# Blocks 0 to 2 run every expert as a dense layer, block 3 keeps its gathered rows

## The chip, the cores and the metric

The kernel runs on one NeuronCore of a Trainium2 chip; the other cores of the chip are idle. Its metric is the device time of one execution in microseconds. In what follows PE is TensorE, DVE is VectorE, ACT is ScalarE, POOL is GpSimd and SP is SyncE, which here only issues transfers. HBM is the memory outside the core.

## The reference, cut to what matters

One decoder layer over 512 tokens of width 1024, all in fp32. A mixer (four retention heads and four differential attention heads) comes first, then a LayerNorm, then PEER, a retrieval over 16384 experts each of which is a single neuron, then a second LayerNorm:

```
proj = x @ w_in                                  # 1024 -> 3584
x = layer_norm(alpha * x + mix @ w_out)          # mixer: retention and attention
q = (x @ w_query)                                # 8 heads, 2 halves of 128
s = einsum('thcd,hckd->thck', q, sub_keys)       # 128 keys for each half
top_s, top_i = top_k(s, 16)                      # best 16 of each half
best_s, pos = top_k(sums of pairs, 16)           # best 16 of the 256 pairs
gate = softmax(best_s)                           # expert number = i * 128 + j
h = gelu(einsum('cd,ced->ce', x, expert_u[idx])) # 128 experts per token
y = einsum('ce,ced->cd', gate * h, expert_v[idx])
x = layer_norm(alpha * x + y)
```

So every token uses 128 of the 16384 rows of expert_u and of expert_v, each row 1024 floats (4 KB).

## The kernel before, in words

The 512 tokens are four blocks of 128 (b = 0 to 3). A block's tokens lie on the 128 partitions. The kernel goes through them in two waves, `WAVES = [[0], [1, 2, 3]]`. The first wave takes block 0 alone through the projection, the mixer, the output projection, LayerNorm, the query and the scores; the second wave does this for blocks 1 to 3 with wider moving operands (384 columns). The weights are loaded by SP as tiles of 2 MB and are loaded once for each wave.

The experts are reached by gathers. POOL issues an indirect DMA per expert slot: for block 0 one of 4 KB per partition for the row of u and another for the row of v (line 475), for blocks 1 to 3 one of 8 KB that brings u and v together (line 461, function `pair`). There are 384 of the latter, each 1 MB, into a ring of 18 slots. For each, DVE multiplies the u half with the tokens and sums along the row (line 1095, `pair_dot`), ACT takes the gelu for four at a time (line 1017), DVE multiplies it with the gate (line 1102), ACT writes the result on the diagonal of a 128x128 tile (line 1025), and PE multiplies this diagonal with the v half and adds it up in PSUM (line 512, `add_pairs`: two matmuls of 512 columns per slot). The release of the slot by PE lets POOL issue the next gather. Block 0's rows are worked off between the steps of the second wave's mixer, some by DVE (lines 1073 and 1087), some by PE (line 499).

The choice of the experts is DVE work: `retrieve(b, s)` handles two of the eight heads of one block, and there are 16 of these calls. It needs the scores of that group of heads, which PE makes in `query` (line 791: queries, line 801: scores against the sub-keys) and ACT copies out of PSUM.

Each engine works off its own instruction list in order. The order is written by hand: the projections (`fill_psum`, line 547 for token-major results and line 553 for head-major ones), the retention steps between them (lines 673 and 683), the attention by block and head (`attend`: scores line 699, transposes line 722, sums line 731), the output projection (line 758), and the transposes of the normalised tokens (line 772). On DVE, `normalise` (lines 1145 to 1151) is the LayerNorm; it runs at the end once more for each block after its sums are read from PSUM (line 1164).

One matmul of the program appears as two records in the trace: the lines `fill_psum` issues 160 matmuls of 128x512 from line 547 (5 groups of columns, 4 blocks, 8 slices of the contraction) and the trace has 320 of them; `add_pairs` issues 768 and the trace has 1024 + 512. Transposes (lines 523, 722, 746, 772) have one record each.

## Time and profile before

| | |
|---|---|
| median of 3 runs | 1634.09 us |
| lowest and highest | 1632.53 and 1640.66 us |
| span of the profiled execution | 1614.6 us |
| PE busy in it | 1300.6 us (81%) |
| DVE busy | 1140.6 us (71%) |
| POOL busy | 735.1 us (46%) |
| ACT busy | 270.3 us (17%) |
| moved by DMA | 603.45 MB, mean 374 GB/s |

The span goes from the first to the last instruction in the trace. The profile gives no other time for the profiled execution; the median of the timed runs lies 19.5 us above the span, and what lies around the span (start and end of the program) is taken as these 19.5 us. Busy time of PE counts records that overlap only once. A DMA share near 1 means that the core's 16 DMA engines had packets in flight all the time.

### The profile page before, as it was taken

How to read it: one execution, taken by the hardware profiler on the slowest of the kernel's cores; microseconds unless marked ns; L12 is line 12 of the kernel's file. 1: busy time of each engine (PE TensorE's matmuls, PEld its weight loads, DVE VectorE, ACT ScalarE, POOL GpSimd, SP SyncE). 2: the span in 40 equal slices, each digit the busy share in tenths (PEclk: the TensorE clock that was granted, in tenths of full speed). 3: DMA queues.
4: the chain of work that ended last, by engine and by line, in shares of the span. 5: the costliest groups of instructions: out<-in, count | busy, mean ns of one | idle time of the engine just before them, and what ended most of it. 6: DMA issues, size and time to landing. Idle time of an engine off the chain costs nothing.

```text
span 1614.6 us, 11652 instructions
## 1 busy us (share of the span) xinstructions
PE 1300.6 (81%) x3512; PEld 625.1 (39%) x3512; DVE 1140.6 (71%) x2715; ACT 270.3 (17%) x766; POOL 735.1 (46%) x645
## 2 busy tenths in 40 slices
PE   8979979986879896787878787777777879787886
PEld 5466436533334554333333332333333323333332
DVE  1349999877888869977676768676767686764544
ACT  0100000122222111121212121212121212121111
POOL 0005456677656455553544343544444445343430
PEclk9989999998989998897989888999998898898899
DMA  9948789899889978999999999999999999999992
GB/s 340 390 149 319 306 287 357 349 407 354 283 286 342 353 279 336 421 422 422 422 421 422 421 421 422 421 422 421 422 421 421 421 422 422 422 422 422 421 422 118
DMA packets 125710, 603.45 MB, mean 374 GB/s; under 512 B 12624, under 2 KB 14928, under 8 KB 76368
## 3 DMA queue, kind: packets, MB, share of 16 engines
q0 software_dynamic: 92160, 536.91, 82.4%
q1 hardware_dynamic: 33488, 65.80, 11.1%
q8 instruction: 28, 0.46, 0.1%
q14 instruction: 34, 0.28, 0.0%
HBM read 600.57 MB, written 2.10 MB: 373 GB/s over the span
## 4 chain that ended last, share of the span: by engine, by line
DMA 40%; DVE 24%; PE 22%; POOL 7%; issue 4%; SPq 1%; ACT 1%; DVEq 0%; POOLq 0%
DMA arena<-uv,idx 38%; PE W L512 7%; POOL arena L475 5%; DVE arena L1095 5%; PE ACC L512 4%; PE W L547 2%; PE W L553 2%; PE W L791 2%; DVE xs L1087 2%; DVE arena L1073 2%; DVE cand L1341 1%; DVE cand L1343 1%; DVE sel L1345 1%; PE ACC L499 1%; DMA arena<-peer_w_query 1%
## 5 line engine op out<-in xcount | busy, mean ns | idle before, releaser
L1095 DVE SCALAR_TENSOR_TENSOR arena<-arena,xs 128x1024 f32<-128x1024 f32 x384 | 466.6, 1226 | 294.2 <-DMA arena<-uv,idx 292.4
L461 POOL DMA_INDIRECT arena<-uv,idx x384 | 432.7, 1127 | 527.4 <-PE W L512 305.9
L512 PE MATMUL W<-arena,fdiag 128*128 128x512 f32 x1024 | 504.2, 653 | 143.8 <-ACT fdiag L1025 143.7
L475 POOL DMA_INDIRECT arena<-uv,idx x232 | 272.9, 1176 | 287.6 <-DVE idx L1351 125.8
L512 PEld LDWEIGHTS W<-arena,fdiag 128*128 128x128 f32 x1024 | 210.3, 209 | 437.0 <-issue 256.1
L512 PE MATMUL ACC<-arena,fdiag 128*128 128x512 f32 x512 | 250.5, 651 | 73.6 <-ACT fdiag L1025 73.6
L512 PEld LDWEIGHTS ACC<-arena,fdiag 128*128 128x128 f32 x512 | 105.3, 209 | 218.9 <-issue 129.0
L1025 ACT ACTIVATE fdiag<-ident,gate 128x128 f32<-128x128 f32 x384 | 123.2, 390 | 356.8 <-DVE gate L1102 356.0
L1073 DVE SCALAR_TENSOR_TENSOR arena<-arena,xs 128x1024 f32<-128x1024 f32 x128 | 151.6, 1225 | 22.9 <-DMA arena<-uv,idx 22.2
L547 PE MATMUL W<-arena 128*128 128x512 f32 x320 | 142.5, 601 | 8.5 <-DMA arena<-w_in 7.8
L1087 DVE SCALAR_TENSOR_TENSOR xs<-arena,gate,xs 128x1024 f32<-128x1024 f32 x80 | 102.7, 1284 | 29.6 <-DMA arena<-uv,idx 23.3
L791 PE MATMUL W<-arena 128*128 128x128 f32 (+1 forms) x512 | 116.8, 391 | 3.5 <-DMA arena<-peer_w_query 2.8
L791 PEld LDWEIGHTS W<-arena 128*128 128x128 f32 x512 | 80.6, 200 | 37.8 <-issue 4.5
L1017 ACT ACTIVATE hid<-hid 128x4 f32<-128x4 f32 x96 | 19.7, 205 | 435.5 <-DVE arena L1095 435.5
L547 PEld LDWEIGHTS W<-arena 128*128 128x128 f32 x320 | 60.3, 193 | 79.9 <-issue 76.4
L553 PE MATMUL W<-arena 128*128 128x128 f32 (+1 forms) x256 | 60.9, 397 | 12.8 <-DVE arena L1197 12.0
L553 PEld LDWEIGHTS W<-arena 128*128 128x128 f32 x256 | 39.9, 198 | 31.5 <-issue 16.4
L758 PE MATMUL X<-arena 128*128 128x512 f32 x96 | 48.2, 655 | 0.7 <-ACT arena L960 0.7
L499 PE MATMUL ACC<-arena,fdiag 128*128 128x512 f32 x96 | 46.2, 629 | 2.9 <-ACT fdiag L918 2.7
L1095 DVE DVE_READ_ACCUMULATOR arena<-arena,xs 128x1 f32 x384 | 31.5, 82 | 0.0
L758 PEld LDWEIGHTS X<-arena 128*128 128x128 f32 x96 | 19.4, 211 | 26.0 <-issue 25.0
L985 ACT ACTIVATE arena<-W 128x384 f32<-128x384 f32 (+1 forms) x20 | 10.3, 513 | 108.6 <-PE W L791 108.6
(184 smaller groups left out, 884.1 us busy)
## 6 DMA issues: line engine op xcount, KB each, us to landing
arena<-w_in SPq DMA_DIRECT2D x13, 2048.0 KB, 12.9
arena<-peer_w_query SPq DMA_DIRECT2D x8, 2048.0 KB, 17.0
arena<-uv,idx POOLq DMA_INDIRECT x616, 25.7
arena<-w_out SPq DMA_DIRECT2D x4, 2048.0 KB, 15.8
arena<-w_in SPq DMA_DIRECT2D x4, 512.0 KB, 6.6
out<-xs SPq DMA_DIRECT2D x4, 512.0 KB, 7.9
arena<-xT SPq DMA_DIRECT2D x1, 1536.0 KB, 19.9
xs<-x SPq DMA_DIRECT2D x1, 1536.0 KB, 17.1
```

The source lines that it names most:

```text
L461: pool.indirect_dma_start(out=fused[slot], out_offset=None, in_=uv, in_offset=bass.IndirectOffsetOnAxis(ap=idx[:, E + n:E + n + 1], axis=0 ...
L475: pool.indirect_dma_start(out=ring[r], out_offset=None, in_=rows, in_offset=bass.IndirectOffsetOnAxis(ap=idx[:, e:e + 1], axis=0), element ...
L499: last = nc.tensor.matmul(ACC[:, half * HW:(half + 1) * HW], fdiag[:, i % ND, :], ring[r][:, half * HW:(half + 1) * HW], start=i == 0, sto ...
L512: last = nc.tensor.matmul(sum_of(b)[:, half * HW:(half + 1) * HW], fdiag[:, n % ND, :], fused[n % NS][:, D + half * HW:D + (half + 1) * HW ...
L547: last = nc.tensor.matmul(bank, actT[:, k, part * P:(part + 1) * P], wts[slot][:, k, :], start=(k == 0), stop=(k == KD - 1))
L553: last = nc.tensor.matmul(bank[:, at:at + n_tok], wts[slot][:, k, h * P:(h + 1) * P], actT[:, k, toks], start=(k == 0), stop=(k == KD - 1))
L758: last = nc.tensor.matmul(X_BANKS[half], mixT[:, k, :], wts[slot_of_out(half)][:, k, :], start=(k == 0), stop=(k == KD - 1))
L791: last = nc.tensor.matmul(dst, wts[slot][:, k, i * P:(i + 1) * P], actT[:, k, toks], start=(k == 0), stop=(k == KD - 1))
L1025: nc.scalar.activation(fdiag[:, n % ND, :], ident[:], ACT.Copy, scale=gate[:, E + n:E + n + 1]).then_inc(pair_diag_ready, 1)
L1073: STT(out=ring[r], in0=ring[r], scalar=1.0, in1=xs[:, 0, :], op0=ALU.mult, op1=ALU.mult, accum_out=hid[:, e:e + 1]).then_inc(slot_used[r], 1)
L1087: STT(out=xs[:, 0, :], in0=ring[r], scalar=gate[:, e:e + 1], in1=xs[:, 0, :], op0=ALU.mult, op1=ALU.add).then_inc(slot_used[r], 1)
L1095: STT(out=fused[slot][:, 0:D], in0=fused[slot][:, 0:D], scalar=1.0, in1=xs[:, b, :], op0=ALU.mult, op1=ALU.mult, accum_out=hid[:, E + n:E ...
```

## The change

Blocks 0 to 2 (384 tokens) no longer gather. Every one of the 16384 experts is computed for all of their tokens, as a dense layer of 128 tiles of 128 experts. Tile j of u (`ut`, 512 KB, laid out on the host) is the stationary operand of 8 matmuls of 384 columns (`up`); ACT writes the gelu into one of 28 hidden tiles; DVE multiplies it with the gates of tile j (`gate_tile`); tile j of v is the moving operand of 6 matmuls of 512 columns that add into six banks of PSUM (`down`). The gates are zero where a token did not choose an expert.

The gate matrix (128 x 384 x 128, 25 MB) is built once. For each token DVE makes two 128x128 one-hot tiles, from the chosen i with the gate and from the chosen j; PE multiplies them (`quad`, four tokens at a time, 96 quads); ACT copies the result to a staging tile and spills 32 tokens at a time to HBM (12 spills of 2 MB in runs of 1 KB). It is read back in the dense loop in 16 parts of 1.5 MB.

Block 3 keeps the gathers, 256 of 512 KB each, into a ring of 10 slots; DVE does both the dot product and the weighed sum, at most nine rows in four steps of the dense loop.

The mixer is one pass over all four blocks: w_in and w_out are loaded once, the query weights once per block (16 loads of 2 MB in place of 8), the query matmuls have 128 columns for every block. Retrieval of block 0 lies between the heads of blocks 2 and 3. The special one-step softmax of block 0 goes. Ten `up` tiles come before the quads, one after every sixth quad, the rest of the first 28 after them. The three dense blocks are summed up, normalised and stored after the last `down`.

The core of the diff (PE, ACT and DVE parts of the new stages, and their order):

```diff
-WAVES = [[0], [1, 2, 3]]
...
+ND = 3
+GB = 3
+TOK = ND * P
+NT = P
+LEAD = 28
+NU = 5
+NV = 5
+NR = 10
+GATE_LEAD = 6
+CJ = 8
+NCH = NT // CJ
+QT = 4
+QUADS = TOK // QT
+STAGE = 32
+STAGE_QUADS = STAGE // QT
+STAGES = TOK // STAGE
+FIRST_U = 10
+U_EVERY = 6
...
+W_SLOTS = [0, 1, 2, 3, 0, 1, 2] + [3, 0] + [1 + i % 2 for i in range(4 * NB)]
+NW = 4
...
+BESIDE = {0: [[], [], [], []],
+          1: [[(OUT, 0)], [(OUT, 1)], [], [(TURN, 0)]],
+          2: [[(OUT, 0)], [(OUT, 1)], [(QUERY, 2)], [(TURN, 1)]],
+          3: [[(OUT, 0)], [(OUT, 1)], [(QUERY, 5)], [(TURN, 2)]]}
+AFTER_HEADS = {0: [], 1: [0], 2: [3], 3: [6]}
+AFTER_TURN = {0: [], 1: [1], 2: [4], 3: [7]}
+ROWS = 2 * E
+ROWS_AT = []
+for step in range(NT):
+    ROWS_AT.append(min(ROWS, (9 * (step + 1)) // 4))
...
+            def load_u(j):
+                if j >= NU:
+                    sp.wait_ge(u_done, j - NU + 1)
+                sp.dma_start(u_tiles[j % NU], ut[j].rearrange("p (k n) -> p k n", k=KD)).then_inc(u_landed[j % NU], 16)
+            def load_v(j):
+                if j >= NV:
+                    sp.wait_ge(v_done, j - NV + 1)
+                sp.dma_start(v_tiles[j % NV], vt[j]).then_inc(v_landed[j % NV], 16)
+            def load_g(c):
+                if c >= 2:
+                    sp.wait_ge(gated, CJ * (c - 1))
+                sp.dma_start(g_tiles[c % 2], gs[c]).then_inc(g_landed[c % 2], 16)
...
+            for j in range(NU, LEAD):
+                load_u(j)
+            for i in range(2):
+                sp.wait_ge(spilled[i], 16 * (STAGES // 2))
+            load_g(0)
+            for j in range(NV):
+                load_v(j)
+            load_g(1)
+            for j in range(LEAD, LEAD + NU - 1):
+                load_u(j)
+            for j in range(NT):
+                if j + LEAD + NU - 1 < NT:
+                    load_u(j + LEAD + NU - 1)
+                if j + NV < NT:
+                    load_v(j + NV)
+                if j % CJ == CJ // 2 and j // CJ + 2 < NCH:
+                    load_g(j // CJ + 2)
...
+            def query(q):
+                b, s = divmod(q, 4)
+                slot, count = wslot(WIN + WOUT + q)
+                pe.wait_ge(w_landed[slot], count)
+                if s == 0:
+                    pe.wait_ge(x1_taken, 2 * (b + 1))
+                if q == 0:
+                    pe.wait_ge(keys_landed, 16)
+                else:
+                    pe.wait_ge(query_taken, q)
+                for i in range(4):
+                    for k in range(KD):
+                        last = nc.tensor.matmul(QBANK[:, i * P:(i + 1) * P], wts[slot][:, k, i * P:(i + 1) * P],
+                                                actT[:, k, b * P:(b + 1) * P], start=(k == 0), stop=(k == KD - 1))
+                last.then_inc(query_ready, 1)
+                pe.wait_ge(query_taken, q + 1)
+                if q:
+                    pe.wait_ge(scores_stored, q)
+                for i in range(4):
+                    last = nc.tensor.matmul(SBANK[:, i * P:(i + 1) * P], qq[:, i, :], keys[:, 4 * s + i, :],
+                                            start=True, stop=True)
+                last.then_inc(keys_scored, 1)
...
+            def up(j):
+                pe.wait_ge(u_landed[j % NU], 16 * (j // NU + 1))
+                if j >= 2:
+                    pe.wait_ge(h_ready, j - 1)
+                for k in range(KD):
+                    last = nc.tensor.matmul(W[:, 2 + j % 2, 0:TOK], u_tiles[j % NU][:, k, :], actT[:, k, 0:TOK],
+                                            start=(k == 0), stop=(k == KD - 1))
+                last.then_inc(u_done, 1)
...
+            def quad(q):
+                pe.wait_ge(hots_ready, q + 1)
+                if q >= 2:
+                    pe.wait_ge(quad_taken, q - 1)
+                for t in range(QT):
+                    last = nc.tensor.matmul(W[:, q % 2, t * P:(t + 1) * P], hot_i[q % 2][:, t, :], hot_j[q % 2][:, t, :],
+                                            start=True, stop=True)
+                last.then_inc(quad_ready, 1)
...
+            def down(j):
+                pe.wait_ge(v_landed[j % NV], 16 * (j // NV + 1))
+                pe.wait_ge(gated, j + 1)
+                for b in range(ND):
+                    for half in range(2):
+                        last = nc.tensor.matmul(SUMS[b][:, half * HW:(half + 1) * HW],
+                                                hidden[j % LEAD][:, b * P:(b + 1) * P],
+                                                v_tiles[j % NV][:, half * HW:(half + 1) * HW],
+                                                start=(j == 0), stop=(j == NT - 1))
+                last.then_inc(v_done, 1)
...
+            score(0, 0)
+            for b in range(NB):
+                attend(b)
+                for q in AFTER_HEADS[b]:
+                    query(q)
+                turn_mixed(b)
+                for q in AFTER_TURN[b]:
+                    query(q)
+                if b < NB - 1:
+                    score(b + 1, 0)
             for half in range(2):
-                out_part(3, half, 0, KD)
-            add_rows(BEFORE_QUERY)
-            turn_x1(3, out_banks(0))
-            query(1, WAVES[1])
-            for b in range(1, NB):
-                add_pairs(b)
+                out_half(NB - 1, half)
+            for q in range(8, 12):
+                query(q)
+            turn_x1(NB - 1)
+            for q in range(12, 16):
+                query(q)
+            for j in range(FIRST_U):
+                up(j)
+            for b in range(ND):
+                turn_picks(b)
+            j = FIRST_U
+            for q in range(QUADS):
+                quad(q)
+                if q % U_EVERY == U_EVERY - 1:
+                    up(j)
+                    j += 1
+            for j in range(j, LEAD):
+                up(j)
+            pe.wait_ge(quad_taken, QUADS)
+            pe.wait_ge(picks_taken, ND)
+            pe.wait_ge(scores_stored, 4 * NB)
+            for j in range(NT):
+                down(j)
+                if j + LEAD < NT:
+                    up(j + LEAD)
...
+            def gelu(j):
+                act.wait_ge(u_done, j + 1)
+                if j >= LEAD:
+                    act.wait_ge(v_done, j - LEAD + 1)
+                nc.scalar.activation(hidden[j % LEAD], W[:, 2 + j % 2, 0:TOK], ACT.Gelu).then_inc(h_ready, 1)
...
+            def take_quad(q):
+                n, at = divmod(q, STAGE_QUADS)
+                if at == 0 and n >= 2:
+                    act.wait_ge(spilled[n % 2], 16 * (n // 2))
+                act.wait_ge(quad_ready, q + 1)
+                nc.scalar.activation(stage[n % 2][:, :, at * QT:(at + 1) * QT, :],
+                                     W[:, q % 2, :].rearrange("p (t c j) -> p c t j", t=QT, c=NCH),
+                                     ACT.Copy).then_inc(quad_taken, 1)
+                if at == STAGE_QUADS - 1:
+                    act.wait_ge(quad_taken, q + 1)
+                    nc.scalar.dma_start(gs[:, :, n * STAGE:(n + 1) * STAGE, :].rearrange("c i t j -> i c t j"),
+                                        stage[n % 2]).then_inc(spilled[n % 2], 16)
...
+            def one_hots(q):
+                b, t0 = divmod(q * QT, P)
+                if q % (P // QT) == 0:
+                    dve.wait_ge(picks_taken, b + 1)
+                if q >= 2:
+                    dve.wait_ge(quad_ready, q - 1)
+                TT(out=hot_j[q % 2], in0=iota_f[:].unsqueeze(1).to_broadcast([P, QT, P]),
+                   in1=picksT[:, b, 1, t0:t0 + QT].unsqueeze(2).to_broadcast([P, QT, P]), op=ALU.is_equal)
+                for t in range(QT):
+                    ins = TS(hot_i[q % 2][:, t, :], iota_f[:], picksT[:, b, 0, t0 + t:t0 + t + 1],
+                             picksT[:, b, 2, t0 + t:t0 + t + 1], ALU.is_equal, ALU.mult)
+                ins.then_inc(hots_ready, 1)
+            def gate_tile(j):
+                c, at = divmod(j, CJ)
+                if at == 0:
+                    dve.wait_ge(g_landed[c % 2], 16 * (c // 2 + 1))
+                dve.wait_ge(h_ready, j + 1)
+                TT(out=hidden[j % LEAD], in0=hidden[j % LEAD], in1=g_tiles[c % 2][:, :, at], op=ALU.mult).then_inc(gated, 1)
...
+            attention(2, [[lambda: best_keys(0, 0)], [best_pairs], [lambda: ln1(1)], [lambda: best_experts(0, 0)]])
+            retrieve(0, 1)
+            attention(3, [[lambda: best_keys(0, 2)], [best_pairs], [lambda: ln1(2)], [lambda: best_experts(0, 2)]])
+            retrieve(0, 3)
+            ln1(3)
+            for b in range(1, ND):
+                for s in range(4):
+                    retrieve(b, s)
+            retrieve(GB, 0)
+            retrieve(GB, 1)
+            gate_norm(0, ND, 1).then_inc(picks_ready, 1)
+            retrieve(GB, 2)
+            retrieve(GB, 3)
+            for q in range(QUADS):
+                one_hots(q)
+            link(gate_norm(GB, NB, 2))
+            for j in range(GATE_LEAD):
+                gate_tile(j)
+            taken = 0
+            for j in range(NT):
+                if j + GATE_LEAD < NT:
+                    gate_tile(j + GATE_LEAD)
+                if j == DOTS_STEP + 1:
+                    residual(GB)
+                if j == DOTS_STEP + 3:
+                    weigh_rows()
+                for n in range(taken, rows_by(j)):
+                    if n < E:
+                        dot(n)
                     else:
-                        rows(BESIDE_HEAD[b])
-                    if (b, h) == WEIGH_AT[1]:
-                        weights(1)
-                    if (b, h) == WEIGH_AT[2]:
-                        weights(2)
-                    softmax_join(b, h)
-                rows(4)
-                if b == 2:
-                    rows(max(0, E - taken[0]))
-                    residual(0)
-                diff_norm(b)
-                rows(AFTER_NORM[b])
```

## Rows read from the trace of the kernel before

**Rows 1.** page, part 2: GB/s moved by DMA in 40 equal slices of 40.4 us.
```profile
GB/s 340 390 149 319 306 287 357 349 407 354 283 286 342 353 279 336 421 422 422 422 421 422 421 421 422 421 422 421 422 421 421 421 422 422 422 422 422 421 422 118
```

**Rows 2.** page, part 4: the chain that ended last, shares by engine, then by line.
```profile
DMA 40%; DVE 24%; PE 22%; POOL 7%; issue 4%; SPq 1%; ACT 1%; DVEq 0%; POOLq 0%
```

**Rows 3.** windows: engines' busy us (x records), PEclk, DMA share, GB/s.
```profile
560.00:600.00 40.00, 39.42 (x138) 24.12 (x137) 27.02 (x59) 5.24 (x10) 16.33 (x16) 1.00 0.67 254
1480.00:1520.00 40.00, 32.03 (x64) 13.20 (x63) 19.45 (x36) 5.70 (x20) 17.65 (x17) 0.87 1.01 421
```

**Rows 4.** groups by line and shape: busy us, mean ns | idle before, releaser.
```profile
L512 PE MATMUL W<-arena,fdiag 128*128 128x512 f32 x1024 | 504.2, 653 | 143.8 <-ACT fdiag L1025 143.7
L1095 DVE SCALAR_TENSOR_TENSOR arena<-arena,xs 128x1024 f32<-128x1024 f32 x384 | 466.6, 1226 | 294.2 <-DMA arena<-uv,idx 292.4
...
L547 PE MATMUL W<-arena 128*128 128x512 f32 x320 | 142.5, 601 | 8.5 <-DMA arena<-w_in 7.8 <-ACT arena L994 0.7
...
L1341 DVE TENSOR_TENSOR cand<-pos_f,iota_f 128x512 f32<-128x512 f32 x32 | 22.1, 692 | 1.1
...
L1229 DVE TENSOR_SCALAR arena<-W,mv,rstd 128x128 f32<-128x128 f32 x16 | 5.5, 405 | 0.1
```

**Rows 5.** timeline of PE, projections: start us, us, what, xcount [idle before].
```profile
172.97 7.03 PE L547 MATMUL W<-arena 128*128 128x512 f32 x16
179.84 0.60 PE L523 MATMUL W<-ident,arena 128*128 128x128 f32 x4
```

**Rows 6.** timeline of PE, a 384-column fill and two retention score groups.
```profile
221.92 5.32 PE L553 MATMUL W<-arena 128*128 128x384 f32 x16
...
242.67 1.95 PE L673 MATMUL ACC<-arena,kT 128*128 128x128 f32 x16
```

**Rows 7.** timeline of PE, one query group of block 0 and the next one's start.
```profile
108.96 7.31 PE L791 MATMUL W<-arena 128*128 128x128 f32 x64
116.95 1.16 PE L801 MATMUL W<-arena 128*128 128x128 f32 x8 [0.69 <-ACT arena L985]
117.95 2.29 PE L791 MATMUL W<-arena 128*128 128x128 f32 x19
```

**Rows 8.** timeline of PE, start; below it, a window of PE: busy, PEclk, DMA, GB/s.
```profile
6.18 9.27 PE L547 MATMUL W<-arena 128*128 128x512 f32 x16 [6.18 <-DMA arena<-w_in]
...
250.00:260.00 10.00, 10.00 (x38) 0.86 0.98 353
```

**Rows 9.** timeline of PE, attention of block 3 and the last output projection.
```profile
462.88 1.13 PE L699 MATMUL W<-dkT,arena 64*128 64x512 f32 x4
...
469.26 0.66 PE L722 MATMUL W<-ident,arena 128*128 128x128 f32 x4
...
471.48 1.05 PE L731 MATMUL W<-arena 128*128 128x128 f32 x8
...
507.18 14.00 PE L758 MATMUL X<-arena 128*128 128x512 f32 x32 [0.74 <-ACT arena L960]
```

**Rows 10.** timeline of DVE: first and last-plus-one row of one retrieval, then of one LayerNorm.
```profile
109.79 0.87 DVE L1309 MAX8 best_v<-arena 128x8 f32<-128x128 f32 x4 [15.18 <-ACT arena L994]
...
125.73 0.86 DVE L1309 MAX8 best_v<-arena 128x8 f32<-128x128 f32 x4
...
473.52 1.22 DVE L1292 SCALAR_TENSOR_TENSOR xs<-xs,X 128x1024 f32<-128x1024 f32 x1
...
481.17 0.16 DVE L1252 RECIPROCAL rz<-zsum 128x2 f32<-128x2 f32 x1
```

**Rows 11.** timeline, the end: after the last matmul.
```profile
1603.85 1.22 DVE L1164 SCALAR_TENSOR_TENSOR xs<-xs,W 128x1024 f32<-128x1024 f32 x1 [7.66 <-PE W L512]
...
1611.61 0.33 SPq L429 DMA_DIRECT2D out<-xs  x1
```

**Rows 12.** page, part 6: DMA issues, KB each, us from issue to landing.
```profile
arena<-w_in SPq DMA_DIRECT2D x13, 2048.0 KB, 12.9
...
arena<-xT SPq DMA_DIRECT2D x1, 1536.0 KB, 19.9
```

1063 lines of the change are left out of this document (347 added, 716 removed).

## The prediction

> **What bounds the kernel now.** Read the bandwidth slices first: from the 17th of 40 on, every slice but the last moves 421 or 422 GB/s [rows 1]. The chain of waits agrees, DMA holds 40% of it, more than any engine [rows 2]. A window of that stage shows PE busy 32.0 of 40 us and DVE 19.5, with the DMA share at 1.01 [rows 3]. The stage is 384 gathers of 1.049 MB; at 421 GB/s one takes 2.49 us, all 957 us. Their DVE work is 467 us, waiting 294 us for transfers [rows 4]. So 957 us of transfers is what can be saved, and the question is what the dense layer costs in their place.
>
> **The price of an fp32 matmul.** The program's 160 matmuls at line 547 are 320 records, so one matmul is two records [rows 4]. Eight of them with 512 columns (16 records), back to back, take 179.84 - 172.97 = 6.87 us [rows 5], 0.859 us each, or 4.0 cycles of the 2.4 GHz clock for a column. Eight with 384 columns last 5.32 us by their record and 3/4 of 6.87 = 5.15 us by cadence [rows 5, 6]. I take 5.15.
>
> **Dense layer.** `up` is 128 tiles of 8 x 384 columns, 5.15 us each; `down` is 128 tiles of 6 x 512, also 6 x 0.859 = 5.15 us. Together 1319 us of PE. That alone exceeds the 957 us of gathers it replaces by 362 us. Beside it in one loop step of 10.3 us: DVE has one 128x384 product (about 0.55 us, 3/4 of the 0.69 us of a 128x512 one [rows 4]) and 2.25 rows at 1.23 us, 3.3 us in all; DMA moves 0.52 (u) + 0.52 (v) + 0.20 (gates) + 2.25 x 0.52 (rows) = 2.4 MB, 5.8 us at 421 GB/s. Both are hidden. In the last 28 steps only `down` is left, 5.15 us against 1.9 MB or 4.5 us while rows remain; still hidden, narrowly.
>
> The Trainium skill, page "Perfetto Trace Analysis", section "Engine Utilization", gives the array's output rate with a factor "÷2 for FP32_LOW_HIGH"; the record's cadence in the trace agrees with it, but the program's matmul is two such records. Read as the price of a whole matmul, the page's rule would make the dense layer 660 us and the change a gain. The page "FP8 and Floating Point Precision", section "TensorE Precision Notes", says four passes, and the 4.0 cycles agree.
>
> Now stage by stage, in the order of the changed kernel's critical engine.
>
> **A. Projections, 227 us.** The first fill starts at 6.18 us and lasts 9.27 us, held by its weights [rows 8]. Then 1.5 MB of xT come ahead of the next fill, 4 us at 390 GB/s [rows 1]: 19.5 us. 27 fills at 6.87 are 185.5 us, eight transposes at 0.43 us 3.4 us [rows 5]. Ten retention scores at 0.98 us [rows 6] and 40 matmuls of the mixes at the same price per record are 18 us. DVE's rotary and norms hide behind the fills; before, fills waited for DVE when rows stood in its queue, and no rows do now.
>
> **B. Attention, 200 us.** The piece between heads is an output half, 14.00/2 = 7.0 us, or a query group. One group of queries and scores takes 117.95 - 108.96 = 9.0 us [rows 7]. A head of block 3 costs PE 1.1 + 0.66 + 1.05 us besides [rows 9]. Block 0 has short serial heads, 3.1 us each, and a tail of 8.5: 21 us. Block 1: two heads with an output half at 9 us, one with a LayerNorm of DVE (481.17 - 473.52 = 7.7 us [rows 10]) at 10, one at 5, two query groups and the transposes 19: 52 us. Blocks 2 and 3 have 40 and 42 us of heads, in which one retrieval of DVE (125.73 - 109.79 = 15.94 us [rows 10]) hides only partly, and 19 us each after them: 59 and 61 us. Sum 193. The clock falls after such waits: a window after one has 0.86 granted though PE is busy throughout [rows 8], part of it at 1.2 GHz; 7 us for that. End at 427 us.
>
> **C. Retrieval, 214 us.** Last output projection 14 us [rows 9], LayerNorm 7.7, then DVE alone: ten retrievals, 159.4 us, gate norm 1.5, two more retrievals, 31.9 [rows 10]. PE has eight query groups (72 us) and ten `up` tiles (51.5 us) beside it and then idles some 75 us. End at 641 us. The eight extra query loads (16 MB) hide: 2 MB land in 12.9 us behind others [rows 12], against 9 us per group and two slots.
>
> **D. Quads, 220 us.** DVE makes one 128x512 comparison (0.62 us, the 0.69 of line 1341 less overlap) and four 128x128 ones with two pointer operands. The trace has these only with a PSUM source, 405 ns (line 1229) [rows 4]. Bounds: 0.14 and 0.40 us each. I take 0.22, near the lower, as both operands are now in SBUF. That is 1.5 us per quad for DVE; PE needs 0.86 to 1.16 [rows 7]. With two buffers, DVE gets only two quads ahead during an `up`. So six quads take 5.15 + 1.1 + 4 x 1.5 + 1.0 = 13.3 us, 13.75 with the clock's dips; 16 times: 220. Bounds: 175 us if PE alone sets it (16 x 10.9), 258 us with 0.40 each.
>
> The Trainium skill, page "VectorE: DVE Perf Modes", section "Mode 2×_2P", says fp32 tensor_scalar between SBUF tiles yields two results a cycle; by an estimate from that page a 128-wide one would be near the lower bound, and the sum would lie at most 15 us lower. No row here has that shape.
>
> **E. Hand-over, 16 us.** Two more `up` tiles 10.3 us; meanwhile the last spill of 2 MB and the first gates of 1.5 MB have to land, one after the other (12.9 us; 5 to 19.9 us [rows 12]); minus the `up` before, 5 us stay bare (0 to 17). Loop starts at 877 us.
>
> **F. Loop, 1175 us.** 128 x 5.15 + 100 x 5.15. With PE busy 39.4 of 40 us the granted clock is 1.00 [rows 3]. End at 2052 us.
>
> **G. Tail, 26 us.** Three joins and LayerNorms where before there was one: 1611.61 - 1603.85 = 7.76 us each, plus 3.0 us to the end [rows 11].
>
> Sum: 227 + 200 + 214 + 220 + 16 + 1175 + 26 = 2078 us span. The profiled execution before has 1614.6, the median of the runs 19.5 more. Predicted: 2097 us, 28% slower. The gains are real but small: 957 us of transfers, the second pass of w_in and w_out, and the mixing of rows with attention (640 us down to 427 plus the queries of 72 us). They are less than 1319 us of dense work, 220 of quads and 75 of idle PE.
>
> **Rivals.**
> 1. *A dense tile costs half* (one record per matmul, or another engine form). For it: nothing in the trace. Against: 320 records for 160 matmuls, and 0.859 us. `up` and `down` would be 2.58 us, the loop would be bound by DMA (279 MB at 421 GB/s = 663 us) and 18 early tiles would save 46: 2097 - 512 - 46 = 1539 us, faster than before. It decides the sign below a loop of 1175 - (2097 - 46 - 1634) = 758 us, some 6.6 us for a full step against my 10.3.
> 2. *The spill sets the quads.* Twelve times 2 MB in runs of 1 KB, from ACT's queue; ACT waits for the spill before last. For it: no large store is in this trace. Against: 18 us per spill is 115 GB/s. If one took 30 us and they ran in series: 360 us, 2237 us in all.
> 3. *The clock falls under long dense load.* If the loop got the 0.91 of the whole span before: 1175/0.912 = 1288, so 2210 us. Against: dense windows have 1.00 [rows 3].
> 4. *Gathers hold the loop:* row transfers with only 10 slots. A row's gates wait on DVE behind it; six gated tiles (31 us at `down` alone) cushion this. 10 us at most, inside the range.
>
> **Numbers.** Forecast 0.85, rival 2 0.07, rival 3 0.05, rival 1 0.02, and 0.01 for anything else, near no change. Range: D from 175 to 258, E -5 to +12, A to C about ±25 together for waits I haven't seen; that is 2030 to 2175, and most of rivals 2 and 3 lies above it. Anything within 0.5% (about what a measurement of this kernel tells from no change) is a "same"; chances are faster 0.02, same 0.01, slower 0.97.
>
> **What would show it.** The changed profile should have PE near 88% busy, the loop at 10.3 us per step with PE never waiting, DMA near 235 GB/s there, the gates' first load at about 865 us, PE idle some 75 us before the quads, and a tail of 26 us. The prediction is wrong if the loop step isn't 10.3 us (F), if the spills' waits show on ACT (D), or if the attention blocks take more than 60 us each (B).

## The result, and the profile after

The changed kernel takes 2097.5 us (median of 4 runs, 2096.1 to 2098.0). The kernel before, run beside it, takes 1633.3 us (1624.4 to 1640.7). The ratio is 1.285, with a 95% interval of 1.280 to 1.290: 28% slower. The forecast was 2097 us.

The page of the changed kernel first: PE's busy time, the granted clock and the GB/s moved in 40 slices of 52.4 us, the chain by engine. It answers to [rows 1, 2].

```profile
PE 1895.3 (90%) x6529; PEld 1076.7 (51%) x6529; DVE 974.7 (47%) x2473; ACT 200.9 (10%) x423; POOL 360.0 (17%) x261
...
PEclk9999789899957999999999999999999999999997
...
GB/s 336 81 68 33 81 81 81 81 134 259 91 110 51 161 149 140 194 384 316 181 232 301 161 262 237 211 261 131 208 338 182 235 310 141 272 268 132 282 101 50
...
PE 78%; DVE 18%; DMA 1%; ACT 1%; issue 1%; SPq 0%; DVEq 0%
```

The plateau at 421 GB/s is gone. DMA held 40% of the chain and holds 1%; PE has gone from 22% to 78%.

Two windows of the changed kernel, with the columns of [rows 3] (PE, PEld, DVE, ACT, POOL busy, PEclk, DMA share, GB/s):

```profile
560.00:600.00 40.00, 17.34 (x54) 9.88 (x52) 38.18 (x145) 3.78 (x6) 0.00 (x0) 0.76 0.17 53
...
1480.00:1520.00 40.00, 40.00 (x110) 20.57 (x109) 21.14 (x20) 2.17 (x5) 17.66 (x13) 1.00 0.66 237
```

In the dense loop PE never rests and DMA is used to two thirds. Earlier, in the retrieval, it is DVE that works nearly without a pause (38.2 of 40 us) and PE that waits. The groups by line answer to [rows 4]:

```profile
L602 PE MATMUL W<-actT,arena 128*128 128x384 f32 x2048 | 682.1, 487 | 4.5 <-DMA arena<-ut 4.5
...
L924 DVE TENSOR_TENSOR arena<-arena 128x384 f32<-128x384 f32 x128 | 108.1, 852 | 660.0 <-DMA arena<-gs 602.8
L631 PE MATMUL X<-arena 128*128 128x512 f32 x512 | 240.7, 592 | 1.4 <-DMA arena<-vt 1.4
...
L914 DVE TENSOR_SCALAR arena<-iota_f,picksT 128x128 f32<-128x128 f32 x384 | 106.3, 340 | 0.0
```

Line 602 is `up`: 1024 matmuls, 2048 records. Line 631 is `down`; it has two more groups of 512 records and 240.6 us for its other banks, 722 us together. Both stages of the layer hold PE for 1404 us by their records (1319 us by the cadence that I used, since records overlap).

The stages on the engine that ends each of them, forecast against measured. The stages end, in the timeline of PE, with the last fill, at the last output projection, at the first quad, with the 16th `up` among the quads, at the first `down`, and at the first join of the tail.

| stage | forecast us | measured us | ends at |
|---|---|---|---|
| A projections | 227 | 222.5 | 222.5 |
| B attention | 200 | 215.4 | 437.9 |
| C retrieval | 214 | 214.1 | 652.1 |
| D quads | 220 | 223.5 | 875.5 |
| E hand-over | 16 | 11.9 | 887.4 |
| F loop | 1175 | 1182.6 | 2070.0 |
| G tail | 26 | 26.0 | 2096.0 |
| span | 2078 | 2096.0 | |
| around the span | 19.5 | 2.0 | |
| time | 2097 | 2098.0 | |

The sum of the stages was 18 us short, and the term "around the span" was 17.5 us too long. That the forecast lies within 1 us of the result is luck: two errors of some 18 us cancelled. Both are explained below.

### The profile page after: what moved, and what is told of

The parts are those of the page before. It is cut to its first block, busy times and chain, and to the rows that moved or that the text cites. A ratio compares the mean times of both kernels' runs of the same rounds, so it can differ in the third digit from the quotient of the medians.

```text
span 2096.0 us, 17382 instructions
## 1 busy us (share of the span) xinstructions
PE 1895.3 (90%) x6529; PEld 1076.7 (51%) x6529; DVE 974.7 (47%) x2473; ACT 200.9 (10%) x423; POOL 360.0 (17%) x261
## 4 chain that ended last, share of the span: by engine, by line
PE 78%; DVE 18%; DMA 1%; ACT 1%; issue 1%; SPq 0%; DVEq 0%
PE W L602 28%; PE ACC L631 10%; PE W L631 10%; PE X L631 10%; PE W L453 7%; DVE arena L914 3%; PE X L558 3%; PE W L450 3%; PE ACC L585 2%; DVE arena L911 2%; PE W L621 2%; DVE cand L1106 1%; DVE cand L1104 1%; DMA arena<-ut 1%; DVE picks L1109 1%
## 5 line engine op out<-in xcount | busy, mean ns | idle before, releaser
L602 PE MATMUL W<-actT,arena 128*128 128x384 f32 x2048 | 682.1, 487 | 4.5 <-DMA arena<-ut 4.5
L413 POOL DMA_INDIRECT arena<-uv,idx x256 | 359.5, 1404 | 1604.8 <-DVE idx L1118 600.3
L602 PEld LDWEIGHTS W<-actT,arena 128*128 128x128 f32 x2048 | 388.9, 191 | 294.3 <-issue 49.5
L924 DVE TENSOR_TENSOR arena<-arena 128x384 f32<-128x384 f32 x128 | 108.1, 852 | 660.0 <-DMA arena<-gs 602.8
L631 PE MATMUL X<-arena 128*128 128x512 f32 x512 | 240.7, 592 | 1.4 <-DMA arena<-vt 1.4
L631 PE MATMUL ACC<-arena 128*128 128x512 f32 x512 | 240.6, 592 | 0.0
L631 PE MATMUL W<-arena 128*128 128x512 f32 x512 | 240.6, 592 | 0.0
L871 DVE SCALAR_TENSOR_TENSOR arena<-arena,xs 128x1024 f32<-128x1024 f32 x128 | 151.3, 1222 | 2.1 <-DMA arena<-uv,idx 2.1
L453 PE MATMUL W<-arena,actT 128*128 128x512 f32 x320 | 141.8, 600 | 6.5 <-DMA arena<-w_in 6.5
L585 PE MATMUL ACC<-actT,arena 128*128 128x128 f32 x1024 | 122.6, 283 | 0.8 <-issue 0.8
L585 PEld LDWEIGHTS ACC<-actT,arena 128*128 128x128 f32 x1024 | 121.4, 200 | 2.8 <-issue 2.8
L911 DVE TENSOR_TENSOR arena<-iota_f,picksT 128x512 f32<-128x512 f32 x96 | 65.9, 686 | 61.4 <-PE W L621 61.4
```

The source lines that it names most:

```text
L413: pool.indirect_dma_start(out=ring[p % NR], out_offset=None, in_=rows, in_offset=bass.IndirectOffsetOnAxis(ap=idx[:, e:e + 1], axis=0), el ...
L453: last = nc.tensor.matmul(bank, actT[:, k, part * P:(part + 1) * P], wts[slot][:, k, :], start=(k == 0), stop=(k == KD - 1))
L585: last = nc.tensor.matmul(QBANK[:, i * P:(i + 1) * P], wts[slot][:, k, i * P:(i + 1) * P], actT[:, k, b * P:(b + 1) * P], start=(k == 0), ...
L602: last = nc.tensor.matmul(W[:, 2 + j % 2, 0:TOK], u_tiles[j % NU][:, k, :], actT[:, k, 0:TOK], start=(k == 0), stop=(k == KD - 1))
L631: last = nc.tensor.matmul(SUMS[b][:, half * HW:(half + 1) * HW], hidden[j % LEAD][:, b * P:(b + 1) * P], v_tiles[j % NV][:, half * HW:(hal ...
L871: STT(out=ring[r], in0=ring[r], scalar=1.0, in1=xs[:, GB, :], op0=ALU.mult, op1=ALU.mult, accum_out=hid[:, e:e + 1]).then_inc(slot_used[r], 1)
```

## The experiments

Spans are compared with spans; the profiled execution of the changed kernel has 2096.0 us. Of most variants there is one execution; where a range is given, there are several. Up to the last output projection ten of the kernels (all but the plain-attention one) have the same code, and yet their traces have its start anywhere from 432.80 to 437.95 us; the changed kernel's is the latest. So up to 5 us of any difference between two spans are the execution's own, and each experiment is read from that start on, stage by stage.

**One pass instead of four.** The dense operands become float16; ScalarE converts each tile after its load (loads stay float32), the hidden and gate tiles are float16 too.

```diff
-                    last = nc.tensor.matmul(W[:, 2 + j % 2, 0:TOK], u_tiles[j % NU][:, k, :], actT[:, k, 0:TOK],
+                    last = nc.tensor.matmul(W[:, 2 + j % 2, 0:TOK], u16[j % 3][:, k, :], x16[:, k, :],
...
-                                                v_tiles[j % NV][:, half * HW:(half + 1) * HW],
+                                                v16[j % 3][:, half * HW:(half + 1) * HW],
...
+                nc.scalar.activation(u16[j % 3], u_tiles[j % NU], ACT.Copy).then_inc(u_cast, 1)
...
+                nc.scalar.activation(v16[j % 3], v_tiles[j % NV], ACT.Copy).then_inc(v_cast, 1)
```

> The operands of the dense layer (up and down) are cast to fp16 by ACT, which is idle for most of the loop (u and v tiles 128x1024 each about 1 us, the hidden tile written as fp16); loads stay fp32, so bytes are the same. Theory (the passes of an fp32 matmul set the loop, 10.3 us a step): an fp16 matmul needs one pass, up and down fall from 5.15 us to about 1.3 us each, and the loop becomes bound by DMA: 279 MB at 421 GB/s, 663 to 720 us in place of 1182. The quads become bound by DVE: 96 x 1.63 = 156 us and some, in place of 218. Span about 2096 - 490 - 55 = 1550 us, 1530 to 1620. Rival (something beside PE holds the step: landing of tiles, the gates on DVE, rows): the loop stays above 1000 us and the span above 1850.

Measured: 1533.3 us (1528.7 to 1533.9) against 1625.6 (1624.8 to 1627.4) of the kernel before, ratio 0.943 (0.942 to 0.945); span 1526.8. Three groups and two windows (the first in the quads, the second in the loop):

```profile
L616 PE MATMUL W<-arena 128*128 128x384 f16 x1024 | 223.3, 371 | 4.4 <-ACT arena L796 4.3
...
L796 ACT ACTIVATE arena<-arena 128x1024 f16<-128x1024 f32 x128 | 135.0, 1056 | 346.5 <-DMA arena<-ut 337.6 <-issue 7.0 <-ACT arena L834 2.0
...
L645 PE MATMUL X<-arena 128*128 128x512 f16 x256 | 95.8, 463 | 274.8 <-ACT arena L803 236.0 <-DVE arena L966 34.3 <-issue 4.4
```

```profile
700.00:740.00 40.00, 31.31 (x225) 26.03 (x223) 39.30 (x120) 19.45 (x32) 0.00 (x0) 1.00 0.65 211
1000.00:1040.00 40.00, 25.60 (x96) 10.69 (x97) 23.34 (x37) 15.93 (x21) 15.66 (x15) 0.79 1.02 411
```

There is one record per matmul now, 1024 where there were 2048. PE waits for the tiles that ScalarE converts, and ScalarE for the loads (337.6 us). The loop, 661.9 us in place of 1182.6, has become what the gathers were, a stage at a DMA share of 1.02. So this change alone turns the sign, by 569 us of span, 521 in the loop, 58 in the quads and 5 in an earlier start, less 14 in the hand-over: the dense layer lost because of the price of an fp32 matmul, not because of its bytes. The clock, 0.79 in that window, should cost nothing, as PE is busy for only 25.6 of 40 us. In the first window, the quads, DVE is busy 39.3 of 40 us.

**Half of `up`.** The layer's first product runs over 4 of the 8 slices; the other half of the sum is left out.

```diff
-                for k in range(KD):
+                for k in range(KD // 2):
```

> up adds only 4 of its 8 slices of the contraction (half of the hidden layer's dot product is left out); everything else stays, fp32 too. Theory (PE time adds up one to one): 100 steps of the loop fall by 2.58 us, 18 tiles beside and after the quads too, 2096 - 258 - 41 - 5 = 1790 us. Rival (DMA at 5.8 us a step or the waits between PE, ACT and DVE set the pace before 7.7 us): above 1850 us.

Measured: span 1792.0 us, 304.0 less. The stages: 5.0 us are the earlier start above; the quads, with 15 `up` between their first and last, end 38.6 us earlier (15 x 2.58 = 38.7); the loop with its 100 `up` takes 922.3 us, 260.3 less (258). The other 13 gave nothing. Ten of them stand in front of PE's idle time before the quads. The last three stand in the hand-over, which lasts 16.9 us from the last quad as in the changed kernel (17.0), only with a wait of 9.02 us in place of 1.39. So in the loop a PE microsecond is a microsecond of the kernel, and in the hand-over transfers set the end.

**Every spill twice.** A second HBM tensor gets a copy of each of the 12 spills, and SP waits for both.

```diff
+                    for to in (gs2, gs):
+                        nc.scalar.dma_start(to[:, :, n * STAGE:(n + 1) * STAGE, :].rearrange("c i t j -> i c t j"),
+                                            stage[n % 2]).then_inc(spilled[n % 2], 16)
```

> Each of the 12 spills is issued twice, the second to a tensor that nobody reads. Theory (the spill hides beside the quads, 7.5 us of landing against 18 us per 32 tokens): only the last one shows, at the hand-over, 2096 + 5 to 8 us. Rival (the spill sets the quads): some 7 us more for each of 12, 2180 us or more.

Measured: span 2096.6, 0.6 us more, which looks like nothing. But this execution was 4.8 us ahead at the last output projection. The quads then take as long as before (218.4 and 218.3 us from first to last; ACT doesn't wait for spills even with twice the bytes), and the hand-over takes 22.9 us from the last quad in place of 17.0. On PE:

```profile
888.63 3.75 PE L632 MATMUL X<-arena 128*128 128x512 f32 x4 [7.28 <-DMA arena<-vt]
```

The second copy costs 5.9 us, all of it in the hand-over, within the 5 to 8 expected; only the head start hid it in the span. Rival 2, that spills set the quads, is refuted.

**Four comparison buffers instead of two.**

```diff
-        hot_i = [part(A3 + i * HW, HW, "p (t n) -> p t n", t=QT) for i in range(2)]
+        hot_i = [part(at, HW, "p (t n) -> p t n", t=QT) for at in (A3, A3 + HW, A3 + 10 * K, A3 + 10 * K + HW)]
...
-                if q >= 2:
-                    dve.wait_ge(quad_ready, q - 1)
+                if q >= 4:
+                    dve.wait_ge(quad_ready, q - 3)
```

> Four one-hot buffers in place of two. Theory (two buffers leave DVE idle while PE does an up tile): six quads no longer take 13.9 us but what PE needs, 5.15 + 6 x 0.95 = 10.9 us; the stage falls from 218 to about 176 us, span 2053. Rival (DVE's own rate or the exchange per quad sets it): under 8 us gained.

Measured: span 2045.9, 50.1 us less. PE's timeline in the changed kernel, one period of six quads, and then DVE's:

```profile
661.88 5.33 PE L602 MATMUL W<-actT,arena 128*128 128x384 f32 x16
667.05 1.95 PE L621 MATMUL W<-arena 128*128 128x128 f32 x16
669.90 1.16 PE L621 MATMUL W<-arena 128*128 128x128 f32 x8 [0.91 <-DVE arena L914]
671.53 1.16 PE L621 MATMUL W<-arena 128*128 128x128 f32 x8 [0.46 <-DVE arena L914]
...
675.78 5.33 PE L602 MATMUL W<-actT,arena 128*128 128x384 f32 x16
```

```profile
668.14 0.69 DVE L911 TENSOR_TENSOR arena<-iota_f,picksT 128x512 f32<-128x512 f32 x1 [4.05 <-PE W L621]
668.75 1.10 DVE L914 TENSOR_SCALAR arena<-iota_f,picksT 128x128 f32<-128x128 f32 x4
669.77 0.68 DVE L911 TENSOR_TENSOR arena<-iota_f,picksT 128x512 f32<-128x512 f32 x1
```

While PE is in an `up`, DVE stands still for 4.05 us with both buffers full; then PE waits for DVE four times. With four buffers:

```profile
664.41 5.81 PE L621 MATMUL W<-arena 128*128 128x128 f32 x48
670.06 5.33 PE L602 MATMUL W<-actT,arena 128*128 128x384 f32 x16
675.22 5.76 PE L621 MATMUL W<-arena 128*128 128x128 f32 x48
680.82 5.33 PE L602 MATMUL W<-actT,arena 128*128 128x384 f32 x16
```

The period is 10.76 us in place of 13.90. Fifteen periods lie between the first and the last quad, 15 x 3.14 = 47.1, and the quads end 47.3 us sooner after their start; 2.0 us are the start of this execution. PE alone sets the period now, 48 records of quads and an `up` without a gap: the lower bound of step D (10.9 us) is what the quads cost once the turns are gone.

**`up` tiles moved into the idle time.** 17 before the gates' norm and 7 after it, in place of 10; the other four go among the quads.

```diff
-FIRST_U = 10
-U_EVERY = 6
+FIRST_U = 17
+SECOND_U = 7
+U_EVERY = 24
...
+            for j in range(FIRST_U, FIRST_U + SECOND_U):
+                up(j)
...
```

> fp32 as in the changed kernel; 17 up tiles come before the picks are turned and 7 right after, in place of 10 and 0; only 4 are left between the quads. Theory (PE idles because DVE's retrieval sets the start of the quads, and the quads are held by DVE while up tiles lie between them): the 14 tiles moved ahead of the quads cost nothing or up to 6 us, the quads fall to DVE's rate, 96 x 1.63 + 4 x 4 = 172 us in place of 218, span 2096 - 40 = 2056. Rival (the idle time before the quads is PE's or ACT's own chain): the start of the quads moves later by the 72 us of the tiles, span 2090 or more.

Measured: span 2053.7, 42.3 us less; from the last output projection to the last quad 392.0 us in place of 432.4, so 40.4 of it are the change. Why there is room, in the changed kernel:

```profile
525.57 51.77 PE L602 MATMUL W<-actT,arena 128*128 128x384 f32 x160
618.34 0.69 PE L612 MATMUL X<-ident,picks 128*128 128x128 f32 x2 [41.00 <-DVE gate L902]
...
652.05 5.17 PE L621 MATMUL W<-arena 128*128 128x128 f32 x24 [29.72 <-DVE arena L914]
```

After the ten `up` tiles PE idles 41.0 and 29.7 us, 70.7 together, waiting for DVE's last retrievals (75 forecast). Fourteen tiles more are 72 us and fill it, not quite for nothing: the first quad starts 10.3 us later after the last output projection (224.4 us in place of 214.1), more than the 6 us that I allowed. The quads then take 167.7 us in place of 218.3, as there are only three `up` left between the first and the last of them.

**No rows.** Block 3's gathers and their DVE work are left out.

> The gathers of block 3 and all its dot products and weighed sums are left out (block 3's expert output is missing); the rest is the changed kernel in fp32. Theory (in the loop PE is the only bound, rows and their 134 MB are hidden): span 2096 within 3 us. Rival (transfers or DVE's rows hold single steps): 10 us or more faster.

Measured: span 2091.1, 4.9 us less. Again the stages: 4.0 us are there at the last output projection, before any row moves. The hand-over is 0.8 us shorter (its wait 0.56 us in place of 1.39), and the loop takes 1182.5 us with the rows left out and 1182.6 with them. Of 134 MB and some 315 us of DVE work the loop feels nothing; rival 4 is refuted.

**Retrieval out of the attention.**

```diff
-            attention(2, [[lambda: best_keys(0, 0)], [best_pairs], [lambda: ln1(1)], [lambda: best_experts(0, 0)]])
+            attention(2, [[], [], [lambda: ln1(1)], []])
+            retrieve(0, 0)
...
```

> Against the changed kernel, the retrieval pieces of blocks 1 and 2 are taken out of the heads of the attention of blocks 2 and 3 and run after it, in one piece each. The attention part of the changed kernel took 215 us where I had forecast 200. Theory 1: the extra 15 us are these pieces on the vector engine, which make TensorE wait and then run at a lower clock after the wait. The attention part then gets 10 to 16 us shorter (to about 200), the retrieval part gets two pieces of 16 us longer (214 to about 246), and the span is 16 to 22 us longer than the changed kernel's 2096: about 2115. Theory 2: the extra 15 us come from the attention blocks themselves (they are as long without the pieces). The attention part then stays at 213 to 216 and the span is about 2128.

Measured: span 2106.1, 10.1 us more, less than either theory. The timeline of PE gives each block. Up to the third block's projection the two executions are together (309.91 and 310.14). The next stretch, from that projection to the next block's, takes 77.2 us, of which 15.8 are the retrieval put between the blocks: 61.4 in place of 66.0. The last one, to the last projection, takes 57.5 in place of 62.0. The ten executions with the pieces have 66.0 to 66.4 us in the third block; in the fourth five of them have 58.9 and five, the changed kernel's among them, 61.6 to 62.0. So the pieces cost 4.6 us in the third block and 1.4 to 4.5 in the fourth. One place in the changed kernel, and the same in this one:

```profile
413.94 1.11 PE L533 MATMUL W<-ident,arena 128*128 128x128 f32 x4 [2.33 <-DVE arena L1034]
415.74 2.07 PE L537 MATMUL W<-arena 128*128 128x128 f32 x8 [0.69 <-ACT arena L738]
```

```profile
423.65 0.66 PE L533 MATMUL W<-ident,arena 128*128 128x128 f32 x4 [1.07 <-DVE arena L1034]
424.99 1.16 PE L537 MATMUL W<-arena 128*128 128x128 f32 x8 [0.69 <-ACT arena L738]
```

The wait is 1.3 us longer with the piece, and the matmuls after it run at half the clock, 2.07 us for what else takes 1.16. But the wait alone doesn't make the clock fall. The trace of the half-`up` run has the same code and the same wait here, without the fall:

```profile
411.71 0.66 PE L533 MATMUL W<-ident,arena 128*128 128x128 f32 x4 [2.35 <-DVE arena L1034]
413.06 1.16 PE L537 MATMUL W<-arena 128*128 128x128 f32 x8 [0.69 <-ACT arena L738]
```

From 405 us to the last projection the granted clock is 1.00 there and 0.90 in the changed kernel. So of the 4.5 us in the fourth block 1.4 come with the piece in each execution, and 3.1 with a lower clock that one execution has and another hasn't; why, no run here shows. As for the pieces moved out: the first costs its full 15.8 us between the blocks, the second only 3.3 us (217.4 from the last projection to the quads, 214.1 before). In the changed kernel DVE idles for 13.99 us during the last projection, as its row shows, and in the plain-attention kernel the piece runs there:

```profile
451.99 1.22 DVE L1053 SCALAR_TENSOR_TENSOR xs<-xs,X 128x1024 f32<-128x1024 f32 x1 [13.99 <-PE X L558]
```

My expectation had missed that idle time. 15.8 + 3.3 - 4.6 - 4.5 = 10.0 of the 10.1 us.

**The kernel before, once more.**

> The kernel before, unchanged, profiled once more, to read the time and the span of one and the same execution. Theory 1: the time is the span and about 2 us, as in each of the runs of the changed kernel so far. Theory 2: it is the span and about 19 us, as I took it in the prediction.

Measured: time 1635.2, span 1633.4, so 1.8 us lie around the span. The span itself is 18.8 us longer than the 1614.6 of the profile shown before. The gather stage is the same (421 or 422 GB/s nearly throughout); the last output projection starts at 526.05 here and at 507.18 [rows 9] there. The kernel before varies from execution to execution in its mixed stage, 1620.6 to 1640.7 us over its runs.

**Comparisons shared with POOL**, in the float16 kernel. POOL makes the tiles of the chosen j one token at a time; four buffers; two more u tiles loaded before the spill.

```diff
+                        for t in range(QT):
+                            ins = nc.gpsimd.tensor_scalar(hot_j[q % 4][:, t, :], iota_f[:],
+                                                          picksT[:, b, 1, t0 + t:t0 + t + 1], None, ALU.is_equal)
```

> As e1 (fp16 operands), with four one-hot buffers, the one-hot tiles of j made by POOL (four 128x128 comparisons a quad) and two u tiles loaded ahead of the wait for the spills. Theory (in e1 DVE sets the quads with 1.63 us each): DVE keeps 4 x 0.28 = 1.1 us; if a comparison takes POOL under 0.35 us the stage falls from 160 to about 135 us, and the time to 1500 us. Rival (POOL's comparison is slow, 0.5 us or more, or the two hold each other up): no gain or a loss, 1550 us and more.

Measured: 1595.4 us (1594.1 to 1595.6), ratio to before 0.980 (0.977 to 0.982): 62 us slower than the first float16 kernel. The group says why:

```profile
L435 POOL TENSOR_SCALAR arena<-iota_f,picksT 128x128 f32<-128x128 f32 x384 | 224.0, 602 | 36.5 <-DVE idx L1176 36.5
```

Four of these are 2.4 us per quad, against 1.63 that DVE alone needs for both sides. The quads take 223.4 us, 2.33 each, in place of 160.5 in the first float16 kernel: 63 us, nearly all of the difference. This kernel's hand-over is 13.4 us shorter and its loop 11.9 longer; the run with the longer lead, below, explains that.

**Float16 without the rows** of block 3.

> As e1, and block 3's gathers and row work are left out. Theory (the fp16 loop is bound by bytes): 145 MB are left of 279, 353 us at 411 GB/s, but then PE's 3 to 3.5 us a step decide, some 400 us; span 1527 - 240 = 1290 us. Rival (in e1 the casts on ACT or the exchange between engines set 5 us a step): 1450 us or more.

Measured: 1214.8 us, span 1212.7, 314 us below the float16 kernel. The 134.2 MB of rows at 411 GB/s are 327 us. One block's gathers move as many bytes as all u and v tiles of the layer. The expected span of 1290 us was 77 too high: PE doesn't set a step, as the layer's loads alone keep DMA as full as with the gathers:

```profile
1000.00:1040.00 40.00, 35.24 (x181) 17.75 (x179) 12.42 (x16) 30.46 (x39) 0.00 (x0) 0.96 1.02 412
```

**Float16, four buffers, longer lead.** LEAD 38, NU 4, `up` tiles 17 and 7 before the quads and then one after every eighth, two u tiles loaded before the spill is awaited. (The "w_in tiles" of the expectation are u tiles, and the kernels that it builds on have 10 `up` ahead of the quads, not 18.)

```diff
-LEAD = 28
-NU = 5
+LEAD = 38
+NU = 4
...
-FIRST_U = 10
-U_EVERY = 6
+FIRST_U = 17
+SECOND_U = 7
+AHEAD = 2
+U_EVERY = 8
...
+            for j in range(LEAD, LEAD + 2):
+                load_u(j)
```

> The float16 kernel (1533 us, one TensorE pass in the dense layer, its operands converted by ScalarE) with the two cheap gains of the single runs added: four buffers of comparisons (50 us less in the float32 kernel, its DVE and TensorE no longer taking turns) and the up matmuls of 24 tiles ahead of the quads rather than 18 (40 us less there), and ten tiles more of lead with two of them loaded before the spill. Theory 1: the float16 loop is bound by its DMA queues (411 GB/s over its whole length), so only bytes taken out of it count: ten more w_in tiles loaded earlier are 5.2 MB of about 12.7 us at 411 GB/s, and the four buffers give nothing as the comparisons are DVE-bound there (39.3 us of 40 busy): 1533 less 13 to 20, about 1517. Theory 2: the quads are still a chain of turns and the four buffers give some 40 us: about 1480. Rival: the longer lead holds up the gathers or the u tiles and it comes out at 1533 or above.

Measured: 1512.9 us (1508.2 to 1514.6), ratio to before 0.930 (0.927 to 0.934), 20 us below the first float16 kernel and the fastest of the kernels that leave nothing out. In the spans (20.7 us apart) the hand-over has 13.6 of it (17.3 us from the last quad in place of 30.9, in which PE had waited 26.55 us for converted v tiles), the quads 4.9 and the loop 1.7. Hand-over and loop are best read as one stretch, from the last quad to the first join, in which DMA is full:

| kernel | us | MB moved | GB/s |
|---|---|---|---|
| first float16 | 692.8 | 276.2 | 399 |
| with POOL | 691.2 | 275.1 | 398 |
| longer lead | 677.4 | 269.8 | 398 |

The kernel with POOL also loads two u tiles ahead of the spill, with the old lead, and its hand-over is as short (17.5 us); its loop gives all but 1.5 us of that back. What pays are the bytes taken out of the stretch: ten more u tiles ahead of it are 5.2 MB, 13 us at 398 GB/s, as theory 1 had it. These kernels differ in more than the lead, and no run changed it alone. The quads on PE of the kernel with the longer lead:

```profile
659.35 1.46 PE L619 MATMUL W<-arena 128*128 128x384 f16 x8
660.65 2.12 PE L638 MATMUL W<-arena 128*128 128x128 f32 x16
...
666.49 1.16 PE L638 MATMUL W<-arena 128*128 128x128 f32 x8 [0.31 <-DVE arena L963]
668.12 1.16 PE L638 MATMUL W<-arena 128*128 128x128 f32 x8 [0.47 <-DVE arena L963]
```

A quad comes every 1.63 us, DVE's time, whatever the buffers: with an `up` this short there are hardly any turns to win. The first two rows also give the price of a float16 `up`: 660.65 - 659.35 = 1.30 us for 8 x 384 columns, 1.0 cycles per column.

## Why the prediction was right, step by step

**The price (right, and it decides).** An `up` starts at 661.88 and the quad behind it at 667.05: 5.17 us, against 5.15 forecast. Float16 takes 1.30, a quarter. Rival 1 (half the price) is refuted for fp32. Its direction is confirmed by the float16 kernel: at 1.0 cycles the loop is DMA-bound, 661.9 us where the rival's sum had 663 for half the price, and the kernel is faster than before. That the times are so near, 1533 us against 1539, is no test of half the price, as in both DMA sets the loop and not PE.

**A, 4.5 us too long.** I charged 4 us for xT before the second fill. The timeline shows the first two fills as one piece, so xT landed beside the weights:

```profile
6.53 16.25 PE L453 MATMUL W<-arena,actT 128*128 128x512 f32 x32 [6.53 <-DMA arena<-w_in]
```

**B, 15.4 us too short: the step that failed.** I said of the retrieval pieces that they "hide only partly" and gave 7 us for the clock in all four blocks. From one block's first scores to the next's, the blocks take 22.7, 59.2, 64.8 and 68.7 us against 21, 52, 59 and 61. More than 60 us was named as a sign that B is wrong, and two blocks show it. Three causes can be told apart. Some 5 us are this execution's own: of the ten with this code five took 210.1 or 210.2 us for B and five, this one among them, 214.8 to 215.6; 2.3 us of that lie in block 1 and 3.1 in block 3. The pieces are 6.0 us by the plain-attention run, and 9.1 with the lower clock of this execution's block 3 counted in. And block 1, which has no piece, is 7 us over here (5 in the shorter executions):

```profile
250.13 8.77 PE L558 MATMUL X<-arena 128*128 128x512 f32 x16
...
261.14 7.13 PE L558 MATMUL X<-arena 128*128 128x512 f32 x16
...
277.45 0.69 PE L533 MATMUL W<-ident,arena 128*128 128x128 f32 x2 [6.86 <-DVE arena L1034]
```

The first output half after the idle time takes 1.6 us more than the second, and the LayerNorm leaves 6.86 us bare. The granted clock is 0.73 from 230 to 300 us. That is read from rows and wasn't tested by a run. The causes overlap, and how they share the 15.4 us to the last few stays open, as does what decides whether the clock falls.

**C (right).** 214.1 against 214, PE idle 70.7 against 75.

**D (3.5 us too short, a term off).** The period is 13.90 us against 13.75, 2.4 us over 16 of them; the first group of six quads is 1.1 us slower still. Four comparisons with two pointers take 1.02 us from start to the next instruction's start (668.75 to 669.77), 0.26 each, where I took 0.22 within bounds of 0.14 and 0.40; a quad costs DVE 1.63 instead of 1.5. The 0.5 us per period that I gave for dips of the clock balanced it: there are none (clock 1.00 from 700 to 740 us). By an estimate from the Trainium skill's page "VectorE: DVE Perf Modes", section "Mode 2×_2P" (two results a cycle), a comparison would be near the lower bound of 0.14 us; the 0.26 measured here is nearly twice that and decides. Whether the mode wasn't in use or a fixed cost per instruction makes the difference, no run here shows. (With 0.14 the sum would have been 20 us lower, 16 x 4 x 0.32, and not at most 15.)

**E (4.1 us too long).** The end of the quads in the changed kernel, on PE, and the first gate load on SP:

```profile
870.36 15.65 PE L602 MATMUL W<-actT,arena 128*128 128x384 f32 x48
887.39 1.96 PE L631 MATMUL X<-arena 128*128 128x512 f32 x4 [1.39 <-DMA arena<-vt]
...
897.30 7.74 PE L602 MATMUL W<-actT,arena 128*128 128x384 f32 x16 [4.52 <-DMA arena<-ut]
```

```profile
878.75 0.33 SPq L346 DMA_DIRECT2D arena<-gs  x1
```

The 48 records are the 16th `up` of step D and the two of E. The bare wait is 1.39 us where I had 5. The run with half of `up` shows that the 17 us from the last quad are the transfers' anyway: the last spill is issued at 871.18 and lands in 7.5 us, SP's first gate load goes at 878.75, then come the v tiles. The u tiles stand behind all these, and a second wait of 4.52 us follows one step later, in F (4.48 us in the run without rows). The 878.75 us are 14 later than the 865 that I named, by which A to D ended later: 875.5 against 861.

**F, 7.6 us too short.** The wait of 4.52 us is one part; the `up` after it takes 7.74 us instead of 5.33, 2.4 us for the lower clock (0.66 granted from 895 to 905 us); the rest is (1182.6 - 6.9)/228 = 5.157 us for a half, where my 1175 us are 5.154. A full step is 10.31 us, as forecast. In the loop proper PE is busy 40.00 of 40.00 us at clock 1.00, and from 900 to 2070 us it is busy 1169.9 of 1170 us at clock 1.00, so rival 3 is refuted. The gate product took 0.85 us, not 0.55; DVE has room, busy 21 of 40 us. PE is busy 90% of the span (88% forecast) and DMA moves 237 GB/s in the loop window (235 forecast).

**G (right).** Two rows and the end of the span, 2096.0; a join takes 7.64 us against 7.76 [rows 11]:

```profile
2069.97 1.22 DVE L950 SCALAR_TENSOR_TENSOR xs<-xs,X 128x1024 f32<-128x1024 f32 x1 [68.49 <-PE W L631]
...
2077.61 1.21 DVE L950 SCALAR_TENSOR_TENSOR xs<-xs,ACC 128x1024 f32<-128x1024 f32 x1
```

**Around the span (wrong, 17.5 us).** I took the 19.5 us between the span of one execution and the median of others as something that every execution pays. It is 2.0 us in the changed kernel and 1.8 us in the kernel before. The 19.5 us were the spread of the kernel before: its profiled execution, 1614.6 us of span, was shorter than any of the later ones (1618.8 us at least). This error had the size of the 18 us that the stages lacked, with the opposite sign.

## What to carry to other kernels

Before gathers are replaced by a dense product, price the product in cycles per column of its own type: here 4.0 in fp32 and 1.0 in float16, and that factor alone decided between 28% slower and 6% faster. Where two engines hand a short chain back and forth and one of them also has a long instruction group in between, count buffers against the length of that group: two buffers more were worth 47 us. Take time and span from the same execution, and read an experiment stage by stage from the point where its code differs: a cost of 5.9 us was invisible in the span, and 4 us of another run were not its own. Where DMA is full, count bytes over the whole stretch: time that a hand-over gains, the loop can give back.

## What the runs showed of the hardware

- A 128x128 comparison with one pointer operand took 602 ns on POOL; with two pointers it took 0.26 us on DVE, back to back (0.34 by the mean record).
- A DVE product of 128x384 took 0.85 us with a strided operand, float32 or float16 (852 and 847 ns).
- A store of 2 MB in runs of 1 KB landed in 7.5 us, and two of them issued together in 10.7.
- The float16 loop, with tile loads and gathers together, moved 411 GB/s in its windows, 401 over its whole length; the gathers of 1 MB held 421 [rows 1].
- ScalarE converts a tile of 128x1024 from float32 to float16 in 1.05 us; with 256 of them ScalarE has 2% of the float16 kernel's chain.
- The same waits were followed by a granted clock of 0.90 in one execution and 1.00 in another of the same code (attention of block 3), worth 3.1 us.
